# The first feed-forward lifts the unscaled h; S5 parameters, angles, bias rows and the attention jobs change places

## The edit

- The first feed-forward turns h before its final norm. A product of two gains (`final.gain`) goes into the lift, two pairs of the lift move into the last projection of the memory layer, and the scale of the final norm enters in `ffn0.scale`. h itself is still scaled by DVE, behind the lift.
- The S5 parameters begin in the last memory layer. The angles go to hooks of the feed-forward (two on DVE, two on POOL).
- `d_skip` is added into the S5 matrices (`dve_s5_skip`), and the scaled copy of u and the product `dve_y` go.
- The bias rows of the sparse attention are written by POOL after the S5 loop.
- The attention jobs alternate between the two token tiles, and their outputs are split by half.

```diff
-        def dve_residual(dve, tag, names, before={}):
+        def dve_residual(dve, tag, names, before={}, convert=True):
 
             for c, name in enumerate(names):
                 if c in before:
                     before[c]()
-                lo_parts(dve, chunk_end(name) + RING - 1)
+                if convert:
+                    lo_parts(dve, chunk_end(name) + RING - 1)
...
+            if l == DEPTH - 1:
+                act_s5_params(act)
             for f in range(2):
                 hi_parts(act, chunk_start(f"out{l}.1") + f + 2 + RING)
                 act_lift(act, f"memq{l}", KT, gcol[f"norm_xattn{l}"], pairs=[f])
+            if l == DEPTH - 1:
+                act_s5_params_2(act)
 
         def dve_mixer(dve, l):
...
+            if l == DEPTH - 1:
+                pe.wait_ge(loads["final"], 32)
+                b = take(pe, "T", "final.gb")
+                nc.tensor.transpose(psum[:, b, 0:KT], nf_rows[0:KT, :], ident[0:KT, 0:KT]).then_inc(*done("lift_pe", "final.gain_turned"))
...
-                for c in range(2):
-                    pe_chunk(pe, f"wo{l}.{c}", tiles_first=None if c else f"mem{l}.olo")
+                turn["A"] += 2
+                pe_chunk(pe, f"wo{l}.0", tiles_first=f"mem{l}.olo", after={2: lambda: pe_s5_params(pe)})
+                pe_chunk(pe, f"wo{l}.1", after={2: lambda: pe_ffn_lift(pe, 0, [0]), 4: lambda: pe_ffn_lift(pe, 0, [1])})
             else:
                 pe_chunk(pe, f"wo{l}.0", tiles_first=f"mem{l}.olo", after={2: lambda: pe_mem_lift(pe, l + 1, [2, 3])})
...
-                act_s5_params_2(act)
+                act.wait_ge(*when("final.gain"))
+                hi_parts(act, chunk_start(f"wo{l}.1") + RING)
+                act_s5_params_3(act)
+                act_lift(act, "ffx0", KT, ffn_gain(0), pairs=[0, 1])
+                return
...
+            if l == DEPTH - 1:
+                dve_s5_reciprocal(dve)
...
+            if l == DEPTH - 1:
+                dve.wait_ge(*when("final.gain_turned"))
+                nc.vector.tensor_tensor(ffn_gain(0), ffn_gain(0), bank("final.gb")[:, 0:KT], ALU.mult
+                                        ).then_inc(*done("norm_dve", "final.gain", frees=("final.gb",)))
...
-                lo_parts(dve, chunk_end(f"wo{l}.0"))
-                dve_s5_reciprocal(dve)
-                dve_residual(dve, f"mem{l}", [f"wo{l}.0", f"wo{l}.1"])
+                def lift_first():
+                    lo_parts(dve, ffn_first[0] + 2)
+                    dve_lift(dve, "ffx0", KT, ffn_gain(0), pairs=[0])
+
+                lo_parts(dve, chunk_end(f"wo{l}.1") + 1)
+                dve.wait_ge(*when("final.gain"))
+                dve_residual(dve, f"mem{l}", [f"wo{l}.0", f"wo{l}.1"], before={1: lift_first}, convert=False)
+                dve_lift(dve, "ffx0", KT, ffn_gain(0), pairs=[1])
+                lo_parts(dve, ffn_first[0] + 3)
...
-            dve_norm(dve, "final", 20)
             dve.wait_ge(*when("final.rstd"))
-            dve.wait_ge(loads["final"], 16)
-            for c in range(2):
-                for t in range(T):
+            dve.wait_ge(*when("ffx0.turned3"))
+            dve.wait_ge(loads["final"], 32)
+            for t in range(T):
+                for c in range(2):
                     hv = h[:, t, 512 * c:512 * c + 512]
...
-            hi_parts(act, u0 + RING)
+            hi_parts(act, u0 + 4 if f == 0 else u0 + RING)
             if lifted < 4:
-                act_norm(act, f"ffn{f}", i, [FFN_AFTER[f] + ".h11"], [FFN_JUNK[f]])
-                act.wait_ge(*when(f"ffn{f}.rstd"))
+                if f == 0:
+                    act_squares(act, "ffn0", lambda t: h[:, t, :], i, D, lambda t: f"final.h1{t}", [FFN_JUNK[f]])
+                    hi_parts(act, u0 + 5)
+                    act_root(act, "ffn0", i, 2)
+                    hi_parts(act, u0 + RING)
+                    nc.scalar.activation(ssq[:, 118:119], ident[:, 0:1], ACT.Silu).then_inc(*done("norm_act", "ffn0.silu_table"))
+                else:
+                    act_norm(act, f"ffn{f}", i, [FFN_AFTER[f] + ".h11"], [FFN_JUNK[f]])
+                act.wait_ge(*when("ffn0.scale" if f == 0 else f"ffn{f}.rstd"))
 
...
             if lifted < 4:
-                dve_norm(dve, f"ffn{f}", i)
+                dve_mean(dve, f"ffn{f}", i, 2, D, f"ffn{f}.sq1")
+                if f == 0:
+                    lo_parts(dve, u0 + 5)
+                dve_rstd(dve, f"ffn{f}", i, 2)
                 dve.wait_ge(*when(f"ffn{f}.rstd"))
+            if f == 0:
+                lo_parts(dve, u0 + RING)
+                nc.vector.tensor_tensor(rstd[:, i:i + 2], rstd[:, i:i + 2], rstd[:, 20:22], ALU.mult
+                                        ).then_inc(*done("norm_dve", "ffn0.scale"))
...
                            pads[h2][0][:, :, s + 1], pads[h2][1][:, :, s + 1], ar, ai, 2 * GCH, 1)
 
-            edges = bucket_edges()
-            pool.wait_ge(*when("s5.relT"))
-            step(nc.gpsimd.memset(bias_r[0:NH, :], NEG), "s5.bias_mask")
-            for b in range(NBUCKET):
-                if edges[b] is None:
-                    continue
-                hi = min(x for x in edges[b + 1:] if x is not None)
-                n = hi - edges[b]
-                step(nc.gpsimd.tensor_copy(bias_r[0:NH, SEQ - hi:SEQ - edges[b]],
-                                           bc1(relT[0:NH, b:b + 1], n)),
-                     f"s5.bias{b}")
-            pool.dma_start(bias_rows[:, 0:SHIFTED], bc(bias_r[0:NH, 0:SKEW + 1], 1, SHIFTED)).then_inc(loads["bias_out"], 16)
-
-            pool.wait_ge(loads["bias_out"], 16)
             pool.wait_ge(*when("s5.C3"))
...
             nc.gpsimd.memset(coef, 0.0).then_inc(*done("s5_pool", "s5.coef0"))
             move_u(pool, 1, U_MOVES[11:16], "s5v")
-            pool.wait_ge(*when("s5.rows"))
-            for a in range(2):
-                pool.wait_ge(loads[f"s5u{a}"], U_DONE[a][0])
-                pool.wait_ge(loads[f"s5v{a}"], U_DONE[a][1])
-                for k in range(4 * a, 4 * a + 4):
-                    nc.gpsimd.tensor_tensor(uT[k].rearrange("p s c -> p c s"), uT[k].rearrange("p s c -> p c s"),
-                                            s5_rows.rearrange("p (c s) -> p c s", s=L4), ALU.mult).then_inc(*done("s5_pool", f"s5.ut{k}"))
-
             pool.wait_ge(*when("s5.bu1"))
             for q in (0, 1, 3):
                 nc.gpsimd.memset(by_sin[q][:, 0, :, 0:1], 0.0).then_inc(*done("s5_pool", f"s5.s0{q}"))
...
-            if n == 3:
-                eng.wait_ge(*when("s5.turns2"))
             ops.tensor_scalar(k, t, MAGIC, MAGIC, ALU.add, ALU.subtract).then_inc(*done(sem, f"s5.round{n}"))
             eng.wait_ge(*when(f"s5.round{n}"))
             ops.tensor_tensor(t, t, k, ALU.subtract).then_inc(*done(sem, f"s5.frac{n}"))
...
+        def dve_s5_skip(dve, h2):
+            same = soft.rearrange("p a b c e -> p (a b c e)")[:, 0:32]
+            if h2 == 0:
+                nc.vector.tensor_reduce(same, ident.rearrange("p (c h) -> p h c", c=4), AX.X, ALU.add).then_inc(*done("s5_dve", "s5.same"))
+                dve.wait_ge(*when("s5.same"))
+            dve.wait_ge(*when(f"s5.Gr{h2}"))
+            for f in range(HJ // 4):
+                k = HJ // 4 * h2 + f
+                g = g_rows[h2][:, f * P + 3 * 32:(f + 1) * P]
+                nc.vector.scalar_tensor_tensor(g, same, gcol["d_skip"][:, k:k + 1], g, ALU.mult, ALU.add
+                                               ).then_inc(*done("s5_dve", f"s5.Gd{h2}" if f == HJ // 4 - 1 else f"s5.Gd{h2}.{f}"))
+
         def pe_s5_gturn(pe, h2):
-            pe.wait_ge(*when(f"s5.Gr{h2}"))
+            pe.wait_ge(*when(f"s5.Gd{h2}"))
             free_bank(pe, SPARE, f"s5.gt{h2}")
...
-                last = nc.tensor.matmul(psum[:, b, t * P:(t + 1) * P], bc1(one, P), s5_diag[:, t], start=True, stop=True)
             for s in range(L4):
                 for t in range(T):
-                    last = nc.tensor.matmul(psum[32 * s:32 * s + 32, b, SEQ + 32 * t:SEQ + 32 * t + 32], bc1(one, 32),
+                    last = nc.tensor.matmul(psum[32 * s:32 * s + 32, b, 32 * t:32 * t + 32], bc1(one, 32),
                                             s5_diag[:, t, s::L4], start=True, stop=True)
             last.then_inc(*done("s5_pe", "s5.row"))
 
...
-            act.wait_ge(*when(f"s5.pre{k}"))
-            nc.scalar.activation(y_gelu[k].rearrange("p (c s) -> p c s", s=L4), uT[k].rearrange("p s c -> p c s"), ACT.Gelu_apprx_tanh
-                                 ).then_inc(*done("s5_act", f"s5.gelu{k}"))
+            act.wait_ge(*when(f"s5.yt{k}"))
+            y = bank(f"s5.ytb{k}")[:, 0:SEQ].rearrange("p (s c) -> p c s", s=L4)
+            nc.scalar.activation(y_gelu[k].rearrange("p (c s) -> p c s", s=L4), y, ACT.Gelu_apprx_tanh
+                                 ).then_inc(*done("s5_act", f"s5.gelu{k}", frees=(f"s5.ytb{k}",)))
             act.wait_ge(*when(f"s5.gelu{k}"))
...
                     scale_u4(q + 4)
-                if q >= 2:
```

(119 more changed lines are left out.)

22 lines of the change are left out of this document (5 added, 17 removed).

## The program it belongs to

```python
def first_block(...):
    for l in range(DEPTH):                       # DEPTH = 2
        h = h + hybrid_mixer(rms_norm(h, norm_mix[l]), ...)
        h = h + memory_cross_attention(rms_norm(h, norm_xattn[l]), mem, ...)
    return rms_norm(h, norm_final)

def second_block(x, ...):
    h = x
    for layer in range(DEPTH):
        h = h + 0.5 * _swiglu(_rmsnorm(h, ffn1_norm[layer]), ffn1_w_in[layer], ffn1_w_out[layer])   # D_FF = 2816
        u = _rmsnorm(h, mix_norm[layer])
        if layer == 0:
            h = h + _s5_mixer(u, ...)            # y = gelu(C x + d_skip * u); y * sigmoid(y @ w_glu)
        else:
            h = h + _nsa_mixer(u, kv, w_qg, q_norm, w_o, rel_bias)   # 16 heads, compressed + selected + window
        h = h + 0.5 * _swiglu(_rmsnorm(h, ffn2_norm[layer]), ffn2_w_in[layer], ffn2_w_out[layer])
        if layer == 0:
            kv = _shared_kv(h, ...)
    return h
```

## Baseline

| what | value |
| --- | --- |
| time, median of 3 (lowest, highest) | 1471.44 us (1470.95, 1473.16) |
| the profiled execution: time, span | 1466.04 us, 1464.3 us |
| mean granted TensorE clock | 0.984 |
| PE busy | 1395.4 us, 95% of the span |
| DVE, ACT, POOL busy | 859 us, 807 us, 326 us |
| chain that ended last | PE 83%, DVE 9%, ACT 5%, issue 2% |

### One profiled run, no edit

How to read it: one execution, slowest core, us unless ns; L and a number is a source line. 1 busy time by engine, 2 the same in 40 slices (tenths; PEclk the granted TensorE clock), 3 DMA queues, 4 the chain that set the end, 5 groups by cost and what they waited for, 6 DMA issues and landing times.

```text
span 1464.3 us, 22199 instructions
## 1 busy us (share of the span) xinstructions
PE 1395.4 (95%) x7424; PEld 1153.8 (79%) x7424; DVE 858.9 (59%) x1260; ACT 807.0 (55%) x1326; POOL 325.9 (22%) x375
## 2 busy tenths in 40 slices
PE   7998989999879999979899999999999999999998
PEld 6886878887758888767788888888888875788887
DVE  6537665446666655669665555555555679555553
ACT  7766566674655454532664444765444568464442
POOL 2011000011158988967210000010000015000000
PEclk9999999999989999978999999999999999999999
DMA  9532635531556555310786565478665420365661
GB/s 333 177 96 73 216 116 175 153 103 44 174 127 189 180 166 163 108 29 16 230 257 189 184 189 187 149 163 221 186 187 188 142 78 16 115 201 186 187 191 52
DMA packets 170863, 224.75 MB, mean 153 GB/s; under 512 B 14856, under 2 KB 114288, under 8 KB 170784
## 3 DMA queue, kind: packets, MB, share of 16 engines
q1 hardware_dynamic: 168016, 217.27, 46.8%
q0 software_dynamic: 2288, 6.15, 2.6%
q10 hardware_dynamic: 480, 0.29, 0.1%
HBM read 221.16 MB, written 1.44 MB: 152 GB/s over the span
## 4 chain that ended last, share of the span: by engine, by line
PE 83%; DVE 9%; ACT 5%; issue 2%; POOL 1%; DMA 0%; ACTq 0%; DVEq 0%; POOLq 0%
PE psum L1619 15%; PE psum L1607 11%; PE psum L1609 11%; PE psum L1608 11%; PE psum L390 8%; PE psum L392 8%; PE psum L391 7%; PE psum L416 2%; DVE w_lo L338 2%; PE psum L527 2%; PE psum L1646 1%; PE psum L536 1%; ACT w_hi L330 1%; DVE arena L561 1%; PE psum L2802 1%
## 5 line engine op out<-in xcount | busy, mean ns | idle before, releaser
L1806 DVE TENSOR_TENSOR w_lo<-w_raw,w_hi 128x1024 fp32r<-128x1024 f32 x216 | 283.5, 1314 | 286.9 <-ACT w_hi L1740 286.8
L1740 ACT ACTIVATE w_hi<-w_raw 128x1024 fp32r<-128x1024 f32 x216 | 228.8, 1060 | 309.0 <-PE psum L1609 216.8
L338 DVE TENSOR_TENSOR w_lo<-w_raw,w_hi 128x1024 fp32r<-128x1024 f32 (+5 forms) x191 | 225.5, 1207 | 119.5 <-ACT w_hi L330 118.2
L1607 PE MATMUL psum<-w_hi,x_hi 128*128 128x512 f32 x704 | 281.0, 399 | 1.5 <-DVE x_lo L442 0.7
L1609 PE MATMUL psum<-w_hi,x_lo 128*128 128x512 f32 x704 | 275.5, 391 | 0.0
L1608 PE MATMUL psum<-w_lo,x_hi 128*128 128x512 f32 x704 | 275.0, 391 | 0.0
L330 ACT ACTIVATE w_hi<-w_raw 128x1024 fp32r<-128x1024 f32 (+5 forms) x191 | 193.1, 1038 | 103.5 <-PE psum L392 58.5
L390 PE MATMUL psum<-w_hi,x_hi 128*128 128x512 f32 (+6 forms) x608 | 230.2, 379 | 3.9 <-DVE x_lo L2943 2.3
L392 PE MATMUL psum<-w_hi,x_lo 128*128 128x512 f32 (+6 forms) x608 | 225.5, 371 | 0.0
L391 PE MATMUL psum<-w_lo,x_hi 128*128 128x512 f32 (+6 forms) x608 | 225.2, 370 | 0.0
L1609 PEld LDWEIGHTS psum<-w_hi,x_lo 128*128 128x128 f32 x704 | 132.6, 188 | 28.6
(11 more groups left out here) (415 smaller groups left out, 1824.8 us busy)
## 6 DMA issues: line engine op xcount, KB each, us to landing
w_raw<-in_ffn_w_in SPq DMA_DIRECT2D x352, 256.0 KB, 3.2
w_raw<-in_ffn_w_out SPq DMA_DIRECT2D x176, 256.0 KB, 2.9
w_raw<-in_w_in SPq DMA_DIRECT2D x88, 256.0 KB, 3.6
w_raw<-in_w_out SPq DMA_DIRECT2D x32, 256.0 KB, 3.6
w_raw<-in_w_kv SPq DMA_DIRECT2D x24, 256.0 KB, 2.9
w_raw<-in_mem_wk SPq DMA_DIRECT2D x16, 256.0 KB, 5.6
w_raw<-in_mem_wv SPq DMA_DIRECT2D x16, 256.0 KB, 5.0
w_raw<-in_mem_wq SPq DMA_DIRECT2D x16, 256.0 KB, 6.4
```

The lines of the kernel that those rows point to most:

```text
L338: nc.vector.tensor_tensor(w_lo[:, s, 0:size(u)], w_raw[:, s, 0:size(u)], w_hi[:, s, 0:size(u)].bitcast(F32), ALU.subtract).then_inc(lo_rea ...
L1607: nc.tensor.matmul(o, xh, whi, start=(kt == 0), stop=False)
L1740: nc.scalar.activation(w_hi[:, s, :], w_raw[:, s, :], ACT.Copy).then_inc(hi_ready, 1)
L1806: nc.vector.tensor_tensor(w_lo[:, s, :], w_raw[:, s, :], w_hi[:, s, :].bitcast(F32), ALU.subtract).then_inc(lo_ready, 1)
```

## Timing with the edit

Faster: a run takes 1.0% less time than it did.

| what | before | after |
| --- | --- | --- |
| time, median (lowest, highest) | 1471.20 us (1467.18, 1473.16) | 1455.74 us (1453.65, 1456.21) |
| ratio of the times, 95% interval | | 0.990 (0.9883 to 0.9916) |
| the profiled execution: time, span | 1466.04 us, 1464.3 us | 1456.21 us, 1454.3 us |
| its mean granted TensorE clock | 0.984 | 0.985 |
| PE busy | 1395.4 us | 1397.1 us |

The kernel is 15.5 us (1.0%) faster. Twelve later executions of the kernel before took 1466.07 to 1471.04 us; the mean granted clock was 0.983 and 0.984 in the three fastest and 0.979 to 0.981 in the nine others.

What follows compares the result with a forecast made beforehand. It took TensorE to bound the kernel, busy 1395.4 of 1464.3 us, so only gaps and low clock could be won. Terms: 10 (raw lift) + 9 (S5 with angles) + 2 (tiles) - 1 (memory layer) = 20 us, giving 1451 us, range 1442 to 1460.

Steps and rivals of the forecast that it cites:

- raw lift: Start of the first feed-forward: closes the 9.2 us wait for the scaled h; 10 us net gain after new waits.
- 2 us of turns: Before the first feed-forward: turns behind the 9.2 us gap, counted as 2 us more gained by the raw lift.
- new waiting near the fifth unit: First feed-forward: PE waits 3 to 4 us for ACT and DVE, which carry two norms while weights must go on.
- The angles: End of the first feed-forward: moving them forward removes PE's 2.9 us wait for L1800 and gives about 1 us of clock.
- The S5 mixer: S5 mixer: row matmuls, a DVE operation per step and POOL's scaled copy of u go; 1 + 8 x 0.4 + 1 = 5 us.
- the term for the loop: S5 loop: DVE loses one 0.47 us operation per step, counted as 8 x 0.4 us gained.
- The wide row matmuls: S5 mixer: the row matmuls of L2252 (1.20 us) go from TensorE, counted as 1 us gained.
- The copy of u that POOL no longer makes: S5 mixer: POOL loses its scaled copy of u, counted as 1 us gained.
- The alternating tiles: Sparse attention: ACT and DVE work stays the same; only the 2.3 us wait for x_lo behind it shrinks, gaining 2 us.
- The memory layer: Last memory layer: S5 parameters on ACT there may cost 1 us.

## Review

### Why the prediction was right in sum, and where its steps failed

The change gained 15.5 us (1471.20 to 1455.74 us), where 20 us were forecast, inside the stated range of 1442 to 1460. **The main cause is the raw lift of the first feed-forward.** With the scaled h lifted again and everything else as changed, the kernel took 1464.6 us; by the ratios (0.9968 against 0.9900 of the kernel before) that is 10 us, two thirds of the whole. That the sum came so near is in part luck: a gain of 4 us for which there was no term took the place of 4 us that were forecast and did not come.

- **The raw lift (the first feed-forward turns h before its final norm), forecast at 10 us net: right in size.** TensorE had stood 9.2 us for h scaled by DVE. In the changed kernel the first matmul of the feed-forward comes 12.6 us after the last projection began instead of 23.1 us, 10.5 us sooner, where 9.2 us of wait and 2 us of turns were counted. The forecast had 3 to 4 us of new waiting near the fifth unit, and it was 3.1 us, for the low part of that unit, which stands behind the squares of the second norm; 1.1 us more came at a later hook. With the fifth unit's parts written ahead of the squares the wait was 3.7 us at the sixth: it is the chain of the norm that costs, not the place of one unit, and some 2 us of that wait (an estimate) were DVE operations stretched beside POOL. The profiles account for 5 to 6 of the 10 us. A part of the rest may be clock: timed executions had a mean granted clock of 0.983 to 0.987 with the raw lift and 0.979 to 0.983 without it, and 0.004 of 1460 us is up to 6 us, an estimate. Where it lies is open.
- **The angles, forecast at 4 us (2.9 us of waiting ahead of the last output units, and 1 us of clock): this step failed.** Before, DVE ran three of four groups of angles behind its last weight parts. Putting them back there changed nothing (1455.1 us). Moved forward, they were still work of DVE ahead of weight parts that TensorE needs, and TensorE waited 2.2 us for the ninth of eleven f_lo, with a granted clock of 0.61 in the 4 us behind. With all of them on POOL that wait was gone, the feed-forward 2.6 us shorter than where only the job order differed, and the kernel took 1453.2 us, which the timed runs alone do not tell from its neighbours (1453.9 us with only the parts of the fifth unit moved). The error was to price a move by the wait at the old place, without asking what the engine would hold up at the new one.
- **The S5 mixer, forecast at 5 us: the term for the loop was too large.** With the skip and the scaled copy of u put back the kernel was slower by 1.3 us (medians) or 2.8 us (ratios). The wide row matmuls, forecast at 1 us, gave 1.2 us. The copy of u that POOL no longer makes, forecast at 1 us, shows in the first step of the loop: 4.62 us before, 3.42 us changed, 4.83 us with the copy put back. What failed is the term for the operation that DVE lost, priced at 0.4 us in each of eight steps. The kernel before ran it only from the fourth step on, and of the four steps there whose starts can be compared, the first two did not change (5.27 to 5.26 us, 5.61 to 5.61 us) and the other two went from 5.43 to 5.23 us: 0.4 us in all, and 0.7 us behind the last step. The rows show why. One of these last steps of DVE before and one after, from the timelines:

```profile
683.55 0.47 DVE L2462 SCALAR_TENSOR_TENSOR w_raw<-w_raw,gain,psum 128x256 f32<-128x256 f32 x1
683.94 1.35 DVE L2424 TENSOR_TENSOR w_raw<-w_raw 128x256 f32<-128x256 f32 x1
685.22 0.94 DVE L2425 TENSOR_TENSOR w_raw<-w_raw 128x256 f32<-128x256 f32 x1
686.26 1.61 DVE L2429 TENSOR_TENSOR_SCAN w_raw<-arena,w_raw 128x256 f32<-128x256 f32 x2
```

```profile
676.61 0.42 DVE L2454 TENSOR_TENSOR w_raw<-w_raw 128x256 f32<-128x256 f32 x1
676.96 1.47 DVE L2455 TENSOR_TENSOR w_raw<-w_raw 128x256 f32<-128x256 f32 x1
678.53 2.10 DVE L2459 TENSOR_TENSOR_SCAN w_raw<-arena,w_raw 128x256 f32<-128x256 f32 x2
```

  The addition fell from 1.35 to 0.42 us, but the subtraction behind it rose from 0.94 to 1.47 us and the two scans from 1.61 to 2.10 us, with the same operands and sizes. DVE has no gap above 0.1 us in either step: what it lost in work it took on in stretched operations while POOL multiplied beside it. The changed kernel's own first two steps show the same addition and subtraction with POOL idle and with POOL at work:

```profile
646.64 0.42 DVE L2454 TENSOR_TENSOR w_raw<-w_raw 128x256 f32<-128x256 f32 x1
646.98 0.42 DVE L2455 TENSOR_TENSOR w_raw<-w_raw 128x256 f32<-128x256 f32 x1
...
650.09 1.43 POOL L2067 TENSOR_TENSOR arena<-w_raw,arena 128x504 f32<-128x504 f32 x1
650.33 1.47 DVE L2454 TENSOR_TENSOR w_raw<-w_raw 128x256 f32<-128x256 f32 x1
...
651.73 0.94 DVE L2455 TENSOR_TENSOR w_raw<-w_raw 128x256 f32<-128x256 f32 x1
```

  With POOL's copy of u put back beside the first step, the two took 0.76 and 1.07 us. The Trainium skill, "SBUF — State Buffer", section "SBUF: two separate sides", describes a port pair that DVE and GpSimd share, and that a DVE operation with two inputs in SBUF and a reading GpSimd operation hold by turns, each blocking the other; the stretched operations here have two such inputs. So that work of POOL stretches these operations is shown in the first step, by a run; that it is what ate the 0.47 us in the later steps is read from the trace, as no run took POOL's products away there.
- **The alternating tiles, forecast at 2 us: not found.** The step that failed is that only the wait behind the attention would change. It shrank from 2.3 to 1.6 us, but the waits inside the attention grew from 1.6 to 3.1 us, so that it took 63.3 us with the alternating order and 62.7 us with the old one. With the old order put back the kernel took 1453.9 us (ratio 0.9904 against 0.9900), the same within the noise.
- **The memory layer, forecast at a loss of 1 us by the S5 parameters: about right in size, not in cause.** Its attention lost 0.7 us (13.1 to 13.8 us). The output projection now waits 1.5 us for the second low part of the attention's output. The change also makes it begin with the other two accumulator banks (`turn["A"] += 2`), which fits, since the second tile's bank is freed by that very operation; no run isolated it.
- **Missed altogether: a wait of 2.5 us that went.** The kernel before had one for f_lo at 591 us. There DVE cleared a table of the S5 matrices (L2209), ACT waited 3.73 us for that and copied for 3.69 us (L2220), and the high parts of the weights and of the hidden values stood behind it. The change clears the table earlier and copies it three slots later. The wait is in none of the profiles with the change or most of it, and the window behind it (592 to 596 us) had a granted clock of 0.59, so some 4 us went that no term had (2.5 us and 0.41 of 4 us, an estimate). By luck it fills the place of the 4 us forecast for the angles. This is read from the traces; no run put it back.

The parts then sum to about 10 (raw lift) + 0 (angles) + 2 (S5) + 0 (attention) - 0.7 (memory layer) + 4 (the table) = 15 us. The kernel with only the scaled h lifted again bears out the rest: it should be some 5 us faster than the kernel before, and was by 0.32%, 4.7 us.

### What to carry to other kernels

Close the longest gap of the bounding engine first, and count the clock with it: that part came in the size that was forecast. When work is moved off the end of a stage, look at what the same engine owes in the slots where it lands; here both waits went only when an engine with time to spare took the work. Before an operation is priced by its length times the steps of a loop, look at which steps have it, and at whether the engine's other operations there are stretched by a neighbour: here the length was 0.47 us, and the steps that lost it gained 0 or 0.2 us.

### What the hardware showed that was not expected

- Executions of one kernel differ with the granted clock: with the angles on POOL they took 1448.71 us at a mean of 0.992 and 1452.83 to 1453.82 us at 0.983 to 0.985. It is not the clock alone: with the scaled h lifted again one execution took 1459.02 us at 0.982 and another 1464.61 us at 0.983. The profiles show a stretch of lower clock in the attention of the second layer's mixer, whose instructions on TensorE are the same in both kernels, windows of before and then of the changed kernel:

```profile
344.00:348.00 4.00, 4.00 (x19) 3.36 (x18) 3.35 (x9) 3.02 (x14) 3.18 (x2) 0.74 0.00 0
348.00:352.00 4.00, 3.05 (x24) 2.47 (x24) 2.50 (x7) 3.66 (x12) 0.00 (x0) 1.00 0.00 0
```

```profile
344.00:348.00 4.00, 4.00 (x15) 3.25 (x13) 2.67 (x7) 2.92 (x12) 2.73 (x2) 0.50 0.00 0
348.00:352.00 4.00, 4.00 (x17) 3.53 (x17) 2.46 (x6) 1.85 (x6) 0.00 (x0) 0.50 0.00 0
```

  Why the clock stays low for longer in one execution than in another is open. The memory attention of layer 1 began at 394.0 to 397.0 us in the five profiles of the table, and one profiled execution lay 5.6 us below the median of its kernel, so a pair of profiles can misplace several us.
- Waits of 2 to 3 us in a stream that is otherwise dense were followed by the lower clock: behind the 3.07 us wait the matmuls started 0.42 us apart for about 3 us, behind the 2.23 us wait the next 4 us had 0.61, and behind the 2.51 us wait of the kernel before 0.59.
- Even DVE operations on 128x2 values were stretched beside POOL. With the parts of the fifth unit ahead of the squares one took 0.98 us and ended at 439.81 us, POOL's at 439.79 us; in the changed kernel one took 0.83 us and ended at 438.67 us, POOL's at 438.66 us. The same lines took 0.16 us at their shortest.
